# A two-layer hybrid trunk (HGRN2 and sliding-window attention): transposes by DMA, gating per head, output projection between attention units

**Profile.** The page is one execution under the profiler, slowest core; times in us unless marked ns, Lnnn a source line. Parts: engine busy times, 40 slices in busy tenths (PEclk is TensorE's granted clock), DMA queues, the critical chain, the costliest instruction groups (busy, mean ns, idle before and its releaser), DMA issues.

```text
span 2875.7 us, 72884 instructions; the slowest of 8 cores (2870.3 to 2875.7 us)
## 1 busy us (share of the span) xinstructions
PE 2523.2 (88%) x22416; PEld 1515.4 (53%) x22416; DVE 2086.7 (73%) x4712; ACT 1560.1 (54%) x2531; POOL 1276.2 (44%) x1493
## 2 busy tenths in 40 slices
PE   3699999999989999899777999999999999999996
PEld 2355555555555555555444555555555555555553
DVE  1477777777687787777557778778778777877874
ACT  1365565565556556556344556556555655655653
POOL 2344544444454454454434444444444445444443
PEclk8799999999999999999889999999999999999998
DMA  9801101101101111110774110110111011011011
GB/s 159 135 24 46 46 24 47 46 31 39 46 32 39 46 37 34 46 41 30 119 133 89 47 46 29 42 46 32 39 46 39 31 46 40 31 46 46 26 37 37
DMA packets 69993, 143.52 MB, mean 50 GB/s; under 512 B 13808, under 2 KB 40688, under 8 KB 69616
## 3 DMA queue, kind: packets, MB, share of 16 engines
q1 hardware_dynamic: 38448, 104.25, 10.6%
q0 software_dynamic: 31168, 34.60, 8.5%
HBM read 139.89 MB, written 33.55 MB: 60 GB/s over the span
## 4 chain that ended last, share of the span: by engine, by line
PE 50%; DVE 23%; issue 16%; ACT 5%; DMA 3%; POOL 2%; DVEq 1%; ACTq 1%; SPq 0%; POOLq 0%
PE P L323 23%; PE P L314 15%; PE P L418 5%; DVE lf L753 3%; DVE PTc L856 3%; DVE PTp L852 2%; DVE ssq L808 2%; DVE tR L845 2%; DVE tR L846 1%; DVE kkT L775 1%; PE pb L396 1%; DVE kkT L777 1%; PE pb L387 1%; DMA Win<-w_in 1%; PE pms L408 1%
## 5 line engine op out<-in xcount | busy, mean ns | idle before, releaser
L323 PE MATMUL P<-Win,xT 128*128 128x512 bf16 (+1 forms) x4608 | 1060.7, 382 | 65.9 <-DVE tR L846 38.6
L323 PEld LDWEIGHTS P<-Win,xT 128*128 128x128 bf16 x4608 | 435.0, 100 | 544.6 <-issue 149.9
L314 PE MATMUL P<-xT,Win 128*128 128x128 bf16 x8192 | 496.6, 221 | 45.9 <-DVE tR L846 34.3
L314 PEld LDWEIGHTS P<-xT,Win 128*128 128x128 bf16 x8192 | 472.8, 99 | 73.1 <-issue 58.1
L418 PE MATMUL P<-Wout,OT 128*128 128x512 bf16 x2048 | 491.1, 384 | 10.9 <-DMA Wout<-w_out 10.9
L1012 POOL TENSOR_TENSOR qa<-tR 128x256 bf16<-128x256 f32 x128 | 93.7, 732 | 677.5 <-DVE tR L843 677.4
L617 ACT ACTIVATE PTc<-pb 128x512 bf16<-128x512 f32 x256 | 153.2, 599 | 325.8 <-PE pb L396 325.8
L418 PEld LDWEIGHTS P<-Wout,OT 128*128 128x128 bf16 x2048 | 181.1, 98 | 253.4 <-issue 73.1
L1023 POOL TENSOR_TENSOR S<-S,ab 128x512 f32<-128x512 f32 x120 | 133.0, 1108 | 299.4 <-ACT ab L599 299.4
L408 PE MATMUL pms<-Vaug,PTp 128*128 128x65 bf16 x960 | 91.4, 194 | 158.4 <-DVE PTc L856 157.8
L856 DVE TENSOR_TENSOR PTc<-PTc,mcur 128x512 bf16<-128x512 bf16 x256 | 220.8, 862 | 1.4 <-ACT PTc L617 1.1
(11 more groups left out here) (103 smaller groups left out, 4647.8 us busy)
## 6 DMA issues: line engine op xcount, KB each, us to landing
xt<-x SPq DMA_DIRECT2D x64, 512.0 KB, 3.6
xr<-x SPq DMA_DIRECT2D x64, 512.0 KB, 3.5
Win<-w_in POOLq DMA_DIRECT2D x24, 1024.0 KB, 19.6
x<-xr SPq DMA_DIRECT2D x32, 512.0 KB, 2.6
out<-xr SPq DMA_DIRECT2D x32, 512.0 KB, 2.6
Wout<-w_out POOLq DMA_DIRECT2D x2, 4096.0 KB, 31.7
cs<-c_cs SPq DMA_DIRECT2D x64, 32.0 KB, 3.4
gpost<-g_post SPq DMA_DIRECT2D x2, 512.0 KB, 13.2
```

The lines of the kernel that those rows point to most:

```text
L314: ins = pe.matmul(bank[:, hh * 128:(hh + 1) * 128], lhsT=Win[:, c, c0 + hh * 128:c0 + (hh + 1) * 128], rhs=xT[:, c, :], start=(c == 0), st ...
L323: ins = pe.matmul(bank[:, 0:w], lhsT=xT[:, c, :], rhs=Win[:, c, c0:c0 + w], start=(c == 0), stop=(c == 7))
```

**Timings so far.**

| | before |
|---|---|
| median of 3 runs | 2887.94 us |
| profiled execution, its own time | 2877.23 us |
| its span, slowest core (all: 2870.3 to 2875.7) | 2875.7 us |
| PE busy | 2523.2 us (88%) |
| DVE busy | 2086.7 us (73%) |
| ACT busy | 1560.1 us (54%) |
| POOL busy | 1276.2 us (44%) |
| chain that ended last: PE, DVE, issue, ACT, DMA | 50%, 23%, 16%, 5%, 3% |
| mean granted TensorE clock of that core | 0.958 |
| DMA, bytes moved | 143.52 MB, mean 50 GB/s |

**Task.**

```python
def hybrid_layer(x, w_in, w_out, g_pre, g_post, lb, g_head, sinks):
    h = rms_norm(x, g_pre)                                    # x: (16, 2048, 1024) f32
    proj = jnp.einsum('bsd,de->bse', h, w_in)                 # 6400 columns
    q_h, f_h, i_h, z_h, q_a, k_a, v_a, z_a = jnp.split(proj, SPLIT_POINTS, axis=-1)
    o_h = hgrn2(q_h, f_h, i_h, lb)                            # 8 heads, 128x128 state, chunks
    o_h = rms_norm(o_h, g_head).reshape(B, S, HG_WIDTH) * jax.nn.silu(z_h)
    q_a, k_a = rotary(q_a), rotary(k_a)                       # 16 query heads of 64, 2 key heads
    o_a = sliding_window_attention(q_a, k_a, v_a, sinks) * jax.nn.silu(z_a)   # window 128
    y = jnp.einsum('bse,ed->bsd', jnp.concatenate([o_h, o_a], axis=-1), w_out)
    return x + rms_norm(y, g_post)

def reference(x, ...):
    for l in range(2):
        x = hybrid_layer(x, ...)
    return x
```

**Patch.** The transposes of kkT, qa, ka and O_bf go from TensorE to five DMA transposes per step, issued by SyncE. The copies of their results from PSUM fall away: on ScalarE those of OT (two), of kkT's (into xk) and of qaT, and on VectorE that of kT. The attention output is divided and gated in one instruction per head, straight from PSUM, where two instructions per unit went through the tile `on`. On TensorE the four parts of the output projection stand between the attention units at other places, and the lists of VectorE, ScalarE and GpSimd are put in another order.

```diff
@@ sync @@
+                    if n is not None:
+                        if n + 2 < G:
+                            load_x(n + 2)
+                            load_cs(n + 2)
+                        sp.wait_ge(s_q2, 3 * (n + 1))
+                        after(sp, s_scc, 4 * n)
+                        sp.dma_start_transpose(out=qaT[:], in_=qa[:]).then_inc(s_qaT, 16)
+                        sp.dma_start_transpose(out=kT[n % 2][:], in_=ka[:]).then_inc(s_kT, 16)
+                    if c is not None:
+                        sp.wait_ge(s_Oh, 2 * (c + 1))
+                        after(sp, s_Y, 2 * c)
+                        sp.dma_start_transpose(out=OT[:, 0:8, :], in_=O_bf[:, 0:1024]).then_inc(s_OT[0], 16)
+                    if n is not None and not last(n):
+                        sp.wait_ge(s_kk, 2 * (n + 1))
+                        sp.wait_ge(s_X, n + 2)
+                        sp.dma_start_transpose(out=xk[:].rearrange("p (c t) -> p c t", c=8), in_=kkT[:].rearrange("p c t -> p (c t)")).then_inc(s_kt, 16)
+                    if c is not None:
+                        sp.wait_ge(s_Oa, 4 * (c + 1))
+                        sp.dma_start_transpose(out=OT[:, 8:16, :], in_=O_bf[:, 1024:2048]).then_inc(s_OT[1], 16)
                     if d is not None:
                         sp.wait_ge(s_yx, d + 1)
                         sp.dma_start(out=(x1 if d < NT else out)[rows(d), :], in_=xr[:]).then_inc(s_st, 16)
...
@@ tensor @@
-                def out_transposes(g, r, bank):
-                def keys_back(g):
-                def att_transposes(g):
...
-                    pe.wait_ge(s_OT, 2 * g + part + 1)
+                    pe.wait_ge(s_OT[part], 16 * (g + 1))
...
+                    if c is not None:
+                        pe.wait_ge(s_qaT, 16 * (c + 1))
+                        pe.wait_ge(s_kT, 16 * (c + 1))
+                        att_prev(c, 0)
                     if d is not None:
                         if n is not None:
+                            pe.wait_ge(s_zs, 4 * n)
...
+                        out_proj(d, 0, 0)
+                    if c is not None:
+                        att_cur(c, 0)
+                        if not last(c):
+                            pe.wait_ge(s_kt, 16 * with_next(c))
+                            pe.wait_ge(s_Ab, 2 * c + 2)
+                            keyvalues(c, 0)
                     if n is not None:
                         pe.wait_ge(s_rcd, 3 * n + 1)
                         proj(n, KV_, P0, s_KV)
                     if c is not None:
+                        att_prev(c, 1)
                     if n is not None:
                         pe.wait_ge(s_rcd, 3 * n + 2)
                         proj_T(n, Q_, P1, s_Q)
                     if c is not None:
                         if not last(c):
                             pe.wait_ge(s_Sa, 2 * with_next(c) - 1)
                             keyvalues(c, 1)
+                        att_cur(c, 1)
+                        att_values(c, 0)
+                    if d is not None:
+                        out_proj(d, 0, 1)
+                    if c is not None:
+                        if first(c):
+                            pe.wait_ge(s_ec, 4 * c + 2)
+                        att_prev(c, 2)
+                        outputs(c, 1)
                     if n is not None:
                         pe.wait_ge(s_rcd, 3 * n + 3)
                         pe.wait_ge(s_Va, n + 1)
                         proj_T(n, Q_ + 1, P0, s_Q)
                     if c is not None:
-                        att_values(c, 0)
-                        att_cur(c, 1)
-                    if d is not None:
-                        out_proj(d, 0, 0)
-                    if c is not None:
-                        outputs(c, 1)
-                        if first(c):
-                            pe.wait_ge(s_ec, 4 * c + 2)
-                        att_prev(c, 2)
-                    if d is not None:
-                        out_proj(d, 0, 1)
-                    if c is not None:
+                        att_cur(c, 2)
                         att_values(c, 1)
-                        att_cur(c, 2)
                     if d is not None:
                         out_proj(d, 1, 0)
...
@@ scalar @@
-                def out_copy(g, r):
-                def copy_kt(g):
-                def copy_qaT(g):
...
@@ vector @@
-                def copy_kT(g):
...
-                    dve.tensor_tensor(out=on[:], in0=pvv[:, :, 0:64], in1=rden[:].unsqueeze(2).broadcast_to([128, 4, 64]), op=ALU.mult).then_inc(s_on, 1)
-                    dve.wait_ge(s_on, k + 1)
                     dve.wait_ge(s_zs, 4 * (g + 1))
-                    if g > 0:
-                        dve.wait_ge(s_TO, 2 * g)
-                    dve.tensor_tensor(out=O_bf[:, 1024 + u * 256:1024 + (u + 1) * 256].rearrange("p (a c) -> p a c", a=4), in0=on[:],
-                                      in1=gate_a[:, hs].rearrange("p (a c) -> p a c", a=4), op=ALU.mult).then_inc(s_Oa, 1)
+                    after(dve, s_OT[1], 16 * g)
+                    for jj in range(4):
+                        v0 = u * 256 + jj * 64
+                        ins = dve.scalar_tensor_tensor(out=O_bf[:, 1024 + v0:1024 + v0 + 64], in0=pvv[:, jj, 0:64], scalar=rden[:, jj:jj + 1],
+                                                       in1=gate_a[:, v0:v0 + 64], op0=ALU.mult, op1=ALU.mult)
+                    ins.then_inc(s_Oa, 1)
...
                     if n is not None:
                         key_gate(n, 0)
+                    if c is not None:
+                        mask(c, 0)
+                    if n is not None:
                         key_gate(n, 1)
-                    if c is not None:
-                        mask(c, 0)
-                    if n is not None:
+                        rope(n, 0, P0[:], 8)
                         cumulate(n, 0)
+                    if c is not None:
+                        mask(c, 1)
+                    if n is not None:
+                        rope(n, 1, P1[:], 8)
+                    if c is not None:
+                        mask_prev(c, 0)
+                    if n is not None:
                         scan(n, 0)
...
```

More of the change, by code:

```diff
@@ L118, in build_program @@
         PTc = [sb("PTc%d" % i, [128, 4, 128], BF16) for i in range(2)]
-        on = sb("on", [128, 4, 64], F32)
         O_bf = sb("O_bf", [128, 2 * D], BF16)
@@ L198, in build_program @@
         s_ab = sem("ab")
-        s_KT = sem("KT")
         s_kt = sem("kt")
-        s_QT = sem("QT")
         s_qaT = sem("qaT")
@@ L230, in build_program @@
         s_rden = sem("rden")
-        s_on = sem("on")
         s_Oa = sem("Oa")
@@ L236, in build_program @@
         s_gh = sem("gh")
-        s_TO = sem("TO")
-        s_OT = sem("OT")
+        s_OT = [sem("OTh"), sem("OTa")]
         s_Y = sem("Y")
@@ L287, in _ @@
                 for n, c, d in steps():
-                    if n is not None and n + 2 < G:
-                        load_x(n + 2)
-                        load_cs(n + 2)
+                    if n is not None:
[17 more added lines that the diff above has]
+                        sp.dma_start_transpose(out=OT[:, 8:16, :], in_=O_bf[:, 1024:2048]).then_inc(s_OT[1], 16)
                     if d is not None:
@@ L330, in X @@
                     ins.then_inc(s_X, 1)
-                def out_transposes(g, r, bank):
[L333 to L336, removed]
-                def keys_back(g):
-                    for hd in range(8):
-                        ins = pe.transpose(out=P2b[:, hd * 128:(hd + 1) * 128], in_=kkT[:, hd, :], identity=ident[:])
-                    ins.then_inc(s_KT, 1)
-                def att_transposes(g):
[L344 to L349, removed]
                 def scores(g, h):
@@ L434, in _ @@
                         pe.wait_ge(s_kk, 2 * (c + 1))
-                        if not last(c):
-                            if n is not None:
[L437 to L441, removed]
                         pe.wait_ge(s_qq, 2 * c + 1)
@@ L456, in _ @@
                         proj(n, QA_ + 1, P1, s_QA)
+                    if c is not None:
+                        pe.wait_ge(s_qaT, 16 * (c + 1))
+                        pe.wait_ge(s_kT, 16 * (c + 1))
+                        att_prev(c, 0)
                     if d is not None:
-                        pe.wait_ge(s_Oh, 2 * (d + 1))
                         if n is not None:
-                            pe.wait_ge(s_zs, 4 * n - 1)
-                            if not last(c):
-                                pe.wait_ge(s_kt, with_next(c))
+                            pe.wait_ge(s_zs, 4 * n)
                         else:
                             pe.wait_ge(s_yn, d)
-                        out_transposes(d, 0, P2b)
+                        out_proj(d, 0, 0)
                     if c is not None:
-                        pe.wait_ge(s_qaT, c + 1)
-                        pe.wait_ge(s_kT, c + 1)
-                        att_prev(c, 0)
```

(105 more changed lines are left out.)

**Forecast.** The prediction took TensorE as the bound, busy 2523.2 of 2875.7 us. It summed 2887.9 - 155.7 = 2732 us, with some 13 us given back in new waits, to 2745 us, range 2650 to 2950.

**Outcome.** The edit cost 2.9% of the run time.

The changed kernel takes 2974.64 us (median of 4 runs, 2970.64 to 3056.38); before, in the same series, 2889.99 us. The ratio is 1.0293, 95% interval 1.0269 to 1.0316: slower.

What follows compares the result with a forecast made beforehand.

Steps and rivals of the forecast that it cites:

- the transposes as time on the path: On TensorE: removing the transposes of O_bf, qa and kkT saves 155.7 us of busy time, nearly all on the path.
- turns into longer waits: On TensorE: less work becomes longer waits for VectorE's masks unless VectorE's time comes down too; no separate size given.
- new waits: On TensorE: some 13 us of the 155.7 us saved is given back in waits that were not there before.
- the going of ScalarE's copies: On ScalarE: the copies were off the path, and their removal brings the exponentials earlier; no size given.
- VectorE's saving: On VectorE: 306.8 us removed, 143 to 287 us added by half-wide instructions; 20 to 164 us off, about 90.
- The rival that I named: On the DMA queue: 256 KB transposes take 12 us or more, queue sets the pace, near 3300 us; slower overall 0.26.

**Why the prediction was wrong.**

**The main cause.** I forecast 2745 us; the kernel took 2974.64, 2.9% more than before. The cause is one place in the new lists. ScalarE's exponential of unit 0's current scores stands behind the decay exponentials, these wait for VectorE's scan, and the change put the scan behind both rotations; TensorE's list has the scores of unit 1, which need the same PSUM bank, ahead of the Q projection. So TensorE stood for 191.4 us in all (2.8 us in most steps, and once 31.3 where the layers change). Behind 53 of the 58 waits of over 2 us the granted clock was 0.50 (1.2 GHz), and the Q projection behind them took 3.2 us on average, up to 3.60, where it takes 1.96 at 1.00 (2.4 GHz). Moving that one exponential ahead of the decays, and nothing else, made the kernel 3.3% faster than before (2789.1 us, 0.9669); moving the scan ahead of the rotations instead gave 0.9726. With the standing left in and filled with useless matmuls the clock stayed up and the kernel came to 1.0024: of the 6.24% between the changed kernel and the one with the exponential moved (called mended below), 2.69 are the clock and 3.55 the standing. So this one place is some 180 us (0.0624 x 2890) of the 230 by which the forecast was too low.

The Trainium skill, "TensorE: Matmul & The Clock Gate", section "What's actually happening", describes a gate with two states that the array's own activity opens. The trace of the changed kernel agrees: it holds the granted levels 1.00 and 0.50 and no other, and in a step read closely the clock was 1.00 before the standing of 2.78 us and 0.50 behind it.

**Where the argument failed: the transposes as time on the path.** I took the 155.7 us of TensorE's transposes of the outputs, queries and keys as nearly all gain. In the order of before they stood in a stretch of each step that VectorE's rotations end, and so they mostly filled TensorE's waiting. With the transposes moved to DMA and the lists otherwise left in that order, the key/value projection's wait for the rotations grew from 38.6 to 125.0 us, other waits grew and the projections ran slower, and the kernel was slower than before (2939.5 us at best, against 2881.25). With as many transposes that nobody reads put back in their places, beside the DMA, it was level with before (1.002). In the new order, mended, a part did come as gain: with the whole change in, TensorE's busy time was 138.4 us below that of before, its standing 48.6 us above, and the span 89.8 us shorter. I had written that less TensorE work "turns into longer waits" unless VectorE comes down, and then booked the whole of it.

**Where the size failed: new waits.** I allowed 13 us for them and did not follow the new lists through the exponentials. One wait alone came to 191.4 us. I had also written that the going of ScalarE's copies brings the exponentials earlier; in a step of the changed kernel read closely, the scores of unit 0 lay ready for 3.26 us before their exponential began. Nor did I reckon that standing is paid a second time in the clock: the same transposed projections took 570.1 us instead of 496.6, and with the standing filled 499.1. Of the two failures this is the larger: it is the 180 us above.

**VectorE's saving: right.** I expected 20 to 164 us, about 90. The per-head instructions took 220.2 us for 1024, and the wait ahead of them grew by 18.2 us over that of the old pair (64.7 against 46.5); 306.8 us were removed, so 68 us came off here. The pace was set elsewhere.

**The rival that I named: did not come about.** I feared 12 us for a 256 KB transpose; it landed in 3.1 to 3.9 us (medians), and TensorE waited for the output's transposes for 4.4 us in all.

What stays open: how much of the mended kernel's gain is due to the per-head gating and how much to the places of the output projection; neither was run alone in the new order. DMA transposes and per-head gating with the lists in the order of before took 1.0278 of before, so these two alone do not give the gain. The largest wait left in the mended kernel, 106.4 us, is that of the attention values for VectorE's gating; no run tried to shorten it.

**What to carry to other kernels.**

Work taken from the busiest engine is only worth its time where that engine is what ends the stretch; look at what its next instruction waits for once the work is gone. When several engines' lists are put in a new order together, follow each in-order list through the others: one independent instruction behind a waiting one (here an exponential behind a scan) can stop the engine two hops away. And look at the clock behind each of TensorE's waits: here waits of 2.8 us cost more than they show, because the matmuls behind them mostly ran at the lower clock, some 78 us in all.

**What the runs showed of the hardware.**

A transposed 256 KB by DMA landed about as fast as a plain load of 512 KB (3.1 to 3.9 us against 3.7) but used far more of the DMA engines: the hardware queue's packets took 25.3% of the engines' time instead of 10.6%, for 172.45 MB instead of 104.25. The Trainium skill, "Advanced Engine Details and Errata", section "X-Bar Transpose (TRN2)", says that such transfers are as fast as regular ones; here a transfer lands as fast, with half the bytes of the load beside it.

VectorE's mask of the current scores took 220.8 us before and 108.2 us after, with the same shape and count. In the kernel before, 59 of the 256 masks ran beside a GpSimd instruction on the state S and took 1.23 us on average, 51 beside one on qqT took 1.48, and the 73 with nothing of GpSimd beside them took 0.42. One of them (GpSimd, then VectorE):

```profile
1017.19 1.04 POOL L1023 TENSOR_TENSOR S<-S,ab 128x512 f32<-128x512 f32 x1 [5.27 <-ACT ab L599]
...
```

```profile
1017.29 1.22 DVE L856 TENSOR_TENSOR PTc<-PTc,mcur 128x512 bf16<-128x512 bf16 x1
```

After the change 8 of the 256 masks meet these two GpSimd instructions; the others run beside none of GpSimd's or, as this one, beside instructions of at most 4 columns, and take 0.42:

```profile
1039.10 0.42 DVE L803 TENSOR_TENSOR PTc<-PTc,mcur 128x512 bf16<-128x512 bf16 x1 [1.18 <-ACT PTc L579]
```

Part of it only moved: the scan's mean went from 1.222 to 1.457 us (62 of 128 now run beside GpSimd's rotation of qa, at 1.71), the scaling of the normed input from 0.771 to 1.608 (59 of 64 now run beside qqT, 2 before). The Trainium skill, "GPSIMD Engine Reference", section "Key points", says that the two engines share SBUF interfaces and contend when VectorE reads two SBUF inputs. The masks and the scan read two and agree, beside GpSimd's wide instructions; beside those of 4 columns the mask was not slowed. The scaling reads one large input, so the words on two inputs do not cover it.
